# Indexer scores: the positive part is kept in PSUM instead of in SBUF slots

## The edit

ScalarE writes the positive part of a head's scores back into the PSUM bank that it reads, and VectorE reads it from there. The SBUF slots and ScalarE's waits for them are gone. The banks of a pair are released by `sc`, VectorE's sum, where they were released by `relu`, ScalarE's pass.

```diff
780.81 1.28 DVE L1329 SCALAR_TENSOR_TENSOR xr<-t,wis,xr 128x1024 f32<-128x1024 f32 x1 in the plan: idx_scores
-            s = add("idx", {"b_full": 2, "relu": 2, "sc": 2}, ring="AB"[h // 2 % 2], jobs=2, freed=["relu"],
+            s = add("idx", {"b_full": 2, "relu": 2, "sc": 2}, ring="AB"[h // 2 % 2], jobs=2, freed=["sc"],
                     wide=wide, t=t, h=h, keys=keys, q_ready=max(q_ready, lo_at["kiT"]), k=idx_n[0],
-                    x2=now["x2_st"], gfree=read_by["G"])
+                    x2=now["x2_st"])
780.81 1.28 DVE L1329 SCALAR_TENSOR_TENSOR xr<-t,wis,xr 128x1024 f32<-128x1024 f32 x1 the slots
-        def relu_slot(k, n):
-
-            if n > CW:
-                return (gz, t2)[k % 2][:, 0:n]
-            return (gz, t2)[k // 2 % 2][:, k % 2 * CW:k % 2 * CW + n]
780.81 1.28 DVE L1329 SCALAR_TENSOR_TENSOR xr<-t,wis,xr 128x1024 f32<-128x1024 f32 x1 ScalarE
                         act_e.wait_ge(sem["b_full"], s.before["b_full"] + j + 1)
-                        last_use = s.before["sc"] + j - (1 if n["keys"] > CW else 3)
-                        if n["k"] >= 4:
-                            act_e.wait_ge(sem["sc"], last_use)
-                        elif n["k"] + j == 0:
-                            act_e.wait_ge(sem[n["gfree"][0]], n["gfree"][1])
-                        nc.scalar.activation(relu_slot(n["k"] + j, n["keys"]), bank(s.banks[j], n["keys"]), ACT.Relu,
+                        nc.scalar.activation(bank(s.banks[j], n["keys"]), bank(s.banks[j], n["keys"]), ACT.Relu,
                                              scale=IDX_SCALE).then_inc(sem["relu"], 1)
780.81 1.28 DVE L1329 SCALAR_TENSOR_TENSOR xr<-t,wis,xr 128x1024 f32<-128x1024 f32 x1 VectorE
-                        src = relu_slot(n["k"] + j, n["keys"])
+                        src = bank(s.banks[j], n["keys"])
```

## What the kernel has to compute

```python
logits = jnp.einsum('bqhd,bkd->bqhk', qi, k_idx).astype(jnp.float32) * (IDX_DIM ** -0.5)
score = jnp.einsum('bqhk,bqh->bqk', jax.nn.relu(logits), wi * (IDX_HEADS ** -0.5))
score = jnp.where(causal[None], score, -jnp.inf)
_, idx = lax.top_k(score, top_k)
```

## Baseline

| | |
|---|---|
| time, median of 3 | 1398.9 us |
| profiled execution, its own time | 1396.51 us |
| its span | 1394.7 us |
| TensorE (PE) busy | 1313.2 us, 94% |
| VectorE (DVE) busy | 802.7 us, 58% |
| ScalarE (ACT) busy | 555.7 us, 40% |
| GpSimd (POOL) busy | 528.0 us, 38% |
| chain that ended last | PE 79%, DVE 10%, POOL 3%, issue 3%, ACT 3% |
| L1329 (sum of a head) in that chain | 2% |

### Profiler output for the unedited kernel

The page is one execution under the profiler, slowest core; times in us unless marked ns, Lnnn a source line. Parts: engine busy times, 40 slices in busy tenths (PEclk is TensorE's granted clock), DMA queues, the critical chain, the costliest instruction groups (busy, mean ns, idle before and its releaser), DMA issues.

```text
span 1394.7 us, 18999 instructions
## 1 busy us (share of the span) xinstructions
PE 1313.2 (94%) x6912; PEld 1118.6 (80%) x6912; DVE 802.7 (58%) x1576; ACT 555.7 (40%) x1116; POOL 528.0 (38%) x720
## 2 busy tenths in 40 slices
PE   5999989999999899999996999999989998999997
PEld 4888878889898788888875788778878897888886
DVE  4432455454555515325578889997977776244233
ACT  4322234444544303214334665566166666023122
POOL 3722014544444635324601023323055664644301
PEclk9999999999999999999999999999999999999999
DMA  6222241211110432224400122243122211322122
GB/s 220 61 76 84 91 126 56 76 47 54 47 54 23 138 101 69 75 63 124 137 7 0 31 92 76 91 128 106 46 87 89 76 61 61 128 95 72 57 65 83
DMA packets 82218, 110.57 MB, mean 79 GB/s; under 512 B 9296, under 2 KB 45392, under 8 KB 82128
## 3 DMA queue, kind: packets, MB, share of 16 engines
q1 hardware_dynamic: 82128, 109.38, 25.0%
HBM read 81.56 MB, written 27.79 MB: 78 GB/s over the span
## 4 chain that ended last, share of the span: by engine, by line
PE 79%; DVE 10%; POOL 3%; issue 3%; ACT 3%; DMA 1%; DVEq 0%; POOLq 0%; SPq 0%; ACTq 0%
PE psum L1468 23%; PE psum L1470 23%; PE psum L1469 23%; PE psum L1621 4%; PE psum L1607 2%; PE psum L1485 2%; DVE xr L1329 2%; DVE gz L1353 1%; DVE p L1155 1%; POOL p L985 1%; ACT p L1113 1%; DVE p L1151 1%; POOL small L984 1%; DVE p L1152 1%; PE psum L1589 1%
## 5 line engine op out<-in xcount | busy, mean ns | idle before, releaser
L1468 PE MATMUL psum<-ring_hi,act_lo 128*128 128x512 f32 x816 | 324.7, 398 | 7.6 <-issue 5.8
L1470 PE MATMUL psum<-ring_hi,act_hi 128*128 128x512 f32 x816 | 321.1, 394 | 0.0
L1469 PE MATMUL psum<-ring_lo,act_hi 128*128 128x512 f32 x816 | 320.9, 393 | 0.0
L971 POOL CAST ring_hi<-raw 128x512 fp32r<-128x512 f32 x128 | 85.7, 670 | 349.3 <-DMA raw<-in_dsa_w_in 151.8
L1143 DVE TENSOR_TENSOR act_lo<-psum,act_hi 128x512 fp32r<-128x512 f32 (+3 forms) x292 | 166.4, 598 | 70.8 <-ACT act_hi L1005 48.5
L1468 PEld LDWEIGHTS psum<-ring_hi,act_lo 128*128 128x128 f32 x816 | 155.3, 190 | 39.8 <-issue 6.0
L1005 ACT ACTIVATE act_hi<-psum 128x512 fp32r<-128x512 f32 (+3 forms) x260 | 123.7, 516 | 154.4 <-PE psum L1621 82.8
L974 POOL TENSOR_TENSOR ring_lo<-raw,ring_hi 128x512 fp32r<-128x512 f32 x128 | 179.3, 1401 | 10.3
L1470 PEld LDWEIGHTS psum<-ring_hi,act_hi 128*128 128x128 f32 x816 | 155.1, 190 | 33.1
L1469 PEld LDWEIGHTS psum<-ring_lo,act_hi 128*128 128x128 f32 x816 | 155.5, 191 | 31.4
L984 POOL TENSOR_TENSOR small<-small 128x1 f32<-128x1 f32 x128 | 70.6, 552 | 233.0 <-ACT p L1113 168.7
(11 more groups left out here) (222 smaller groups left out, 2484.7 us busy)
## 6 DMA issues: line engine op xcount, KB each, us to landing
raw<-in_dsa_w_in SPq DMA_DIRECT2D x48, 256.0 KB, 3.1
gz<-z_scratch SPq DMA_DIRECT2D x16, 512.0 KB, 3.6
raw<-in_ple_w_gate SPq DMA_DIRECT2D x32, 256.0 KB, 3.1
raw<-in_mla_w_in SPq DMA_DIRECT2D x24, 256.0 KB, 3.1
xr<-in_x SPq DMA_DIRECT2D x8, 512.0 KB, 5.9
z_scratch<-gz SPq DMA_DIRECT2D x16, 256.0 KB, 2.0
pe_scratch<-t SPq DMA_DIRECT2D x8, 512.0 KB, 3.5
raw<-in_mla_w_out SPq DMA_DIRECT2D x16, 256.0 KB, 3.5
```

The costliest lines, as they stand in the source:

```text
L971: last = nc.gpsimd.tensor_copy(dst, src[:, c0:c0 + cols])
L1468: nc.tensor.matmul(dst, lhs(1), rhs(0), start=start, stop=False)
L1469: nc.tensor.matmul(dst, lhs(0), rhs(1), start=False, stop=False)
L1470: return nc.tensor.matmul(dst, lhs(0), rhs(0), start=False, stop=stop)
```

## Forecast, written ahead of the run

VectorE was taken to set the indexer's pace, with longer PSUM holds delaying TensorE: 1.6 + 1 + 1.1 + 0.8 + 1.5 + 1.6 + 0.5 = 8.1 us more, giving 1407.0 us, range 1401.0 to 1413.0.

## Timing with the edit

Slower: a run takes 0.74% more time than it did.

The changed kernel takes 1408.4 us (median of 11 runs, 1398.92 to 1412.57) where the kernel before, run beside it, takes 1396.7 us (11 runs, 1391.59 to 1400.18). The ratio is 1.0074, 95% interval 1.0058 to 1.0090: slower by 0.0074 x 1396.7 = 10.3 us (the two medians alone differ by 11.7 us). The profiled execution took 1411.1 us, its span is 1409.3 us. Within each kernel the longer executions are, on the whole, those with the lower granted clock over the whole execution: 1398.9 us at 0.991 and 1412.6 us at 0.980 in the changed kernel; 1391.5 us at 0.989 and 1400.3 us at 0.981 in the kernel before (14 runs of it beside the experiments).

The account below looks back on a forecast made before the run.

Parts of the forecast that it names:

- Nothing is gained by taking away the slots, as VectorE sets the pace: Indexer, about 713 to 788 us: VectorE's passes keep number and length; only ScalarE's slot waits go, which VectorE hardly ever feels.
- The transposes behind tile 2 come about 2.1 us later and the next rotation 1.6 us; behind tile 3 it is 1 us: Transposes at 716.32 wait for sums of tile 2's heads 2 and 3, delaying projection and rotation; after tile 3 more room.
- Behind tile 4 another 1.1 us, all passed on: Transposes at 745.02 wait for head 6's sum, ending at 746.08, instead of its positive part: 1.1 us, reaching VectorE whole.
- The first product loses up to 0.53 us a tile, 1.5 us in all: Each tile's first product, 0.75 us, may take a sum's 1.28 from PSUM; six tiles up to 2 us, 1.5 taken.
- Behind tile 5 it is 0.8 us, the closing pair's matmuls wait 1.6 us more, and wide pairs idle 0.5 us: After tile 5 0.8 us; closing pair waits for head 3's sum, ending at 782.09, 1.6 us; small idle times 0.5 us.
- Behind the stretch nothing gives it back: After the indexer TensorE is full, so none of the 8.1 us added there is recovered.
- A pause of TensorE could lower its clock, so the range reaches higher: A further TensorE pause could lower its granted clock; no size in the sum, only a range reaching up to 1413.0 us.

## Afterwards

### Why the prediction was right

The forecast was 1407.0 us, 8.1 us more than before. The measured loss is 10.3 us (ratio 1.0074, 1.0058 to 1.0090), 1408.4 us. The sign, the place and the mechanism were right; one cost was left to the range and should have been a term. That it came so near is in part luck, as the last point below says.

**The main cause** is the longer hold of the PSUM banks: with the banks released at VectorE's sum and nothing else changed, the kernel took 1406.0 us, 8.1 us more than before (0.58%, 0.36 to 0.80). In the changed kernel TensorE waits 1.84, 1.69 + 0.49 and 1.62 us for sums ahead of the transposes behind tiles 2, 3 and 4, where before it had waited only in the third place, for ScalarE's pass (1.62 and 1.19 us in two profiles). The projections behind them hold up VectorE, which waits 3.19, 2.67 and 3.92 us where it had waited only 2.85 us in the third place.

**In the stretch of the indexer the costs add up.** Read from the first profile of each kernel, from the rotation of tile 4 (some 713 us into the span) to ScalarE's copy of the first V piece, just behind the indexer, it takes 74.70 us before, 79.69 with the hold and the sums in PSUM but the first product from SBUF, 81.67 with that too and TensorE's two waits filled with matmuls, 84.85 in the changed kernel. So 4.99 us are the hold, 1.98 the first product's operand, 3.18 the fall of the clock behind two waits: 10.15 us. The 4.99 us understate the hold, as the kernel before has a pause of 2.83 us and half clock of its own in the stretch. Of the two kernels in between there is one profile each; two profiles of the kernel before differ by 0.52 us in this stretch, two of the changed kernel by 0.01.

Point by point:

- *Nothing is gained by taking away the slots, as VectorE sets the pace.* Right. ScalarE had waited some 12 us for slots (3.5 + 4.0 + 4.5 us) and VectorE 1.7 us for ScalarE; the sums take the same time from PSUM (1.284 us for 1024 keys, 1.285 from SBUF) and still set the pace.
- *The transposes behind tile 2 come about 2.1 us later and the next rotation 1.6 us; behind tile 3 it is 1 us.* Right at full clock: counted from tile 4's rotation, the transposes end 2.1 us later with the longer hold alone, and the rotations come 1.6 and 1.05 us later; with the waits filled it is 1.8 and 1.3 us. In the changed kernel it is 3.35 and 2.90 us, as the clock falls.
- *Behind tile 4 another 1.1 us, all passed on.* The wait was right (VectorE's went from 2.85 to 3.92 us), but the part from tile 6's rotation to tile 7's grew only by 0.53 us between the first profiles of the two kernels, by 1.02 between the second. The kernel before had its own fall of the clock at tile 4's scores, in both profiles. In the first profiles the changed kernel ran the same sixteen matmuls from 743.63 to the start of the last at 746.29, against 736.06 to 740.31 before: 2.66 us for 4.25, and so got 1.6 us back. The fall of the kernel before, from its timeline of TensorE:

```profile
736.06 0.47 PE L1589 MATMUL psum<-kpe_lo,head_w_hi 128*128 128x512 f32 x1 [2.83 <-DVE p L1152]
...
738.56 0.63 PE L1589 MATMUL psum<-kpe_hi,head_w_hi 128*128 128x512 f32 x1
```

- *The first product loses up to 0.53 us a tile, 1.5 us in all.* It measured 1.98 us in the stretch. At 1024 keys it takes 1.283 us instead of 0.752, and the six together 5.67 us instead of 3.50. The Trainium skill (VectorE: DVE Perf Modes, "Why PSUM operands drop a tier") says that VectorE's faster mode for float32 needs both read ports of SBUF, and that PSUM has only one, so that a float32 operand in PSUM goes at the plain rate. The trace agrees for the first product, 0.752 us from SBUF and 1.283 from PSUM; the sums, which read two tensors, take the same time from either.
- *Behind tile 5 it is 0.8 us, the closing pair's matmuls wait 1.6 us more, and wide pairs idle 0.5 us.* The part from tile 7's rotation to the V copy grew by 3.37 us. The closing pair started 5.62 us behind the first product of its tile (786.31 to 791.93) where it had been 3.41: 2.2 us more, of which 0.53 are the first product and 1.7 the wait, as forecast. From tile 5's first product to tile 6's it is 1.17 us more (11.41 for 10.24), of which 0.39 are the first product: 0.8, as forecast. From tile 6's to tile 7's it is 10.52 us in both kernels: the 0.5 us of idle time did not show, and even the longer first product is made up there, as the kernel before waits 0.73 us for ScalarE in that tile.
- *Behind the stretch nothing gives it back.* Right as far as two profiles of each show: the rest took 609.8 and 606.9 us in two profiles of the changed kernel, 606.6 and 607.4 before.
- *A pause of TensorE could lower its clock, so the range reaches higher.* This is the step that was mis-sized: the fall was held possible and given no term. It came in both profiled executions of the changed kernel, behind the waits of 1.84 and 1.69 us: matmuls of 0.63 us (0.39 at full clock) for some 3 us each time, granted clock 0.87 from 713 to 740 us where it was 0.94 before. With the waits filled, the clock was 1.00 and the stretch 3.18 us shorter. With the first product in SBUF the waits were 1.64 and 1.40 us, the clock stayed at 1.00 too, and the kernel took 1403.3 us. The Trainium skill (TensorE: Matmul & The Clock Gate, "Part 1: The HAM clock gate") says that the array's clock has a full and a half level and follows how busy the engine has lately been; the 0.39 and 0.63 us of the same matmul agree in direction. That this fall is part of the total time is not shown: with the waits filled the kernel took 1408.8 us, at a mean granted clock over the execution of 0.983 (0.984 in the changed kernel, 0.985 in the kernel before). Nor had the forecast a term for the half clock of the kernel before at tile 4's scores, which the changed kernel did not have. The two leave a difference of 3.18 - 1.6 = 1.6 us in the stretch, so a part of the nearness is luck. So is it that the forecast of 8.1 us equals the 8.1 us of the longer hold alone: the forecast counts 1.5 us of the first product, and that run has none.

### What to carry to other kernels

Where a buffer is kept for one reader more, look up in the order of the producing engine what takes that buffer next. Here the next user was not only the score matmuls but transposes for the next tile, with a projection of some 5.5 us in line behind them, and 1.8 us of wait became some 3 us of delay in the profiles in which the clock fell behind it. To take away a slot was worth nothing, since the engine that waited for it was not the one that set the pace. Where an engine makes a pass over the data anyway, let it write to a place that frees the scarce bank early: that was worth 8.1 us here. A short new wait ahead of TensorE deserves a term for its clock, weighed by a chance.

### What the runs showed that I had not expected

- A wait longer by a fifth of a microsecond went with another clock: behind the wait of 1.84 us at tile 2 it fell in two of two profiles, behind 1.64 us in the same place it stayed at 1.00 in both kernels that had that wait (the longer hold alone, and the first product from SBUF). The length of the wait does not decide it alone: at tile 4's scores the clock fell behind a wait of 1.58 us with the longer hold alone, and stayed up behind 1.58 us with the first product from SBUF; ahead of the transposes behind tile 5 all six profiles with the longer hold have a wait of 1.85 to 1.87 us, and it fell behind one of them.
- VectorE's product of one tensor and a column takes 0.415 us from SBUF and 0.610 us from PSUM at 384 keys, 0.752 and 1.283 us at 1024; the sum of two tensors takes 1.285 and 1.284 us. ScalarE's pass was a little shorter into PSUM than into SBUF, 1.006 against 1.028 us for 1024 keys. The Trainium skill (ScalarE: Activation LUTs, "Step-by-step: what each stage is for") says that a result of ScalarE gets to PSUM faster than to SBUF, which is of use only if TensorE does not need most of PSUM; both halves agree with this case, the second by the 8.1 us that the longer hold cost.
- Useless matmuls in two waits of TensorE kept the clock up there, for a gain of 3.18 us in the stretch and none in the time (1408.8 us).
